# A hybrid layer on one core: fp32 projections as one plain product instead of three rounded ones

## The chip, the cores and the metric

The kernel runs on one core of a Trainium2 chip. The metric is the device time of one execution in microseconds. Before the change it is 1780.56 us, the median of 3 runs (1778.57 to 1784.09).

## What is computed

One layer with four branches over 1024 prompt tokens and 8 decode tokens (1032 columns in all), model width 1024, everything in fp32. Cut to what matters here:

```python
h = rms_norm(x, lw['norm_w'])
proj = einsum('bsd,de->bse', h, lw['w_in']) + lw['b_in']      # 1024 -> 10252
dn_qkv, dn_z, dn_b, dn_a, lru_x, lru_g, fq, fk, fv, ff, fg, mq, mg, mgate = split(proj)
# out_a: causal conv, gated delta rule;  out_b: causal conv, gated linear recurrence
# out_c: forgetting attention;           out_m: attention on a memory of 256 tokens
mk, mv = split(einsum('bmd,de->bme', rms_norm(mem), w_mem_kv))
up = einsum('bsnw,nwd->bsnd', stack([out_a, out_b, out_c, out_m]), lw['w_branch'])
merged = sum(sigmoid(mgate) * up, over the four branches)
y = x + einsum('bsd,de->bse', merged, lw['w_out'])
```

The decode tokens use caches and states in place of the prompt's own past. The outputs are y, the new keys, values, states and convolution tails.

## The kernel before, in words

**Tiles.** All projections work on transposed activations: 128 features on the partitions, 1032 tokens along the row. A weight tile is 1024 x 128 (512 KB, 8 steps k of 128 rows), for the branches 512 x 128 (4 steps). There are 80 tiles of `w_in`, 8 of `w_mem_kv` and 32 of `w_branch`, in one order fixed in `build` (line 3071) by `plan`. A step of a tile takes the 1032 tokens in three groups of 344 columns, each into its own PSUM bank; the memory tiles have one group of 256 columns. `SmallColumns` projects 12 single columns in 8 steps of the same three groups (line 643).

**Three rounded products.** TensorE is given operands of the type fp32r (rounded fp32). To keep the accuracy, each operand is split into a rounded high half and a low half, and high x high, high x low and low x high are summed in PSUM: `project_step`, line 272, the matmuls on line 282. `project` (287) runs the steps of one tile, with hooks for other work between the steps.

**The weights.** SP loads a tile into one of two raw slots (`loads`, 237). ACT writes the high half (`split_hi`, line 251), POOL the low half (`split_lo`, line 258); in the memory tiles DVE does the latter. There are two slots of each half. A load waits until the low half of the tile two before is written; ACT's high half also waits until TensorE is done with the tile two before. Where in an engine's program these splits stand is written out by hand: every stage calls `K.loads`, `K.split_hi` and `K.split_lo` up to a named tile, between its own operations.

**The activations.** `setup` (297) squares the rows of x on ACT, scales them, transposes them on TensorE (line 458, 64 calls), and writes `hH` from PSUM by ACT (line 380) and `hL` by DVE (429). The steps of the first tile are interleaved with the last transposes (`ready`, 492). The memory rows are done in the same way into `memH` and `memL` (`UnitsAndMemory`, 1477). `BranchIn` (1012) multiplies a branch by its gate (DVE, 1023) and splits it (ACT 1027, DVE 1031).

**The stages**, in order: the convolution input of the delta branch (12 tiles, `conv_tiles`), its gate (4, `gate_branch`), memory keys and values (8), the delta rule over 8 chunks with 18 gate tiles between its dependent steps (`delta_rule`), fox keys with the decode of the delta rule beside them on DVE and POOL (4, `DeltaDecode`), values (4), queries (4), the fox attention with 10 gate tiles in between (`attend`), the fox gate (4), merges of branch 2 and 0 (`Merge`, 1034), the recurrence (8, with plain fp32 products of 344 columns on line 2208), the merge of branch 1, memory queries (4), memory attention with 4 gate tiles, and the merge of branch 3 with the output. Stages are joined without a barrier except at four places; there every engine waits (line 194).

**The output** (`merge_and_output`, 1188). The activations are `merged`, split again (ACT 1271, DVE), the stationary operand is 128 tokens of them, the moving one 512 columns of `w_out`. There are 18 units (2 halves of the columns, 8 prompt tiles of tokens and the 8 decode tokens), each of 8 steps of three matmuls, line 1309. `w_out` comes in eight loads of 512 KB (1225) and is split by ACT and POOL (1252). DVE adds x (1298), SP stores y. The gates of the merges come back from DRAM into three buffers (1068).

The attention, the delta rule and the transposes use plain fp32 operands throughout; among them are the scores on line 2759 (128 to 512 columns), the values on 2781 and the recurrence's line 2208:

```python
# 2202, in a loop over 24 values of x
pe.matmul(K.ps[:, 6 + x % 2, 0:G3], self.BD[:, r, t], K.OT[:, t, g * G3:(g + 1) * G3], start=True,
          stop=True).then_inc(N["product"], 1)
```

Of the kernel before, what the change touches and what calls it, by code (L numbers as in the profile page):

```python
# [16 lines left out]
F32 = mybir.dt.float32  # L17
F32R = mybir.dt.float32r
# [27 lines left out]
RSQRT_SEED = float(0x5F3759DF)  # L46

# [77 lines left out]
class Kernel:  # L125


    def __init__(self, nc, ins, outs, ctx):
# [20 lines left out]
        at = nc.sbuf_base  # L149
        self.OT = sb("branch_in", [P, H, TOK])  # L150
        self.OT_r = self.rounded("branch_in_r", at)
        self.dn_convs = self.dn_space.enter_context(nc.sbuf_tensor("dn_conv_states", [P, 12, 24], F32))

        self.w_loaded = [sem("w_loaded0"), sem("w_loaded1")]
        self.w_hi, self.w_lo = sem("w_hi"), sem("w_lo")
# [3 lines left out]
        self.at_load = self.at_hi = self.at_lo = 0  # L159
# [37 lines left out]
    def rounded(self, name, at):  # L197

        return self.nc.alloc_sbuf_tensor_at(name, [P, H, TOK], F32R, offset=at)

    @contextmanager
    def gate_buffer(self, name):

        at = self.nc.sbuf_base
        with self.nc.sbuf_tensor(name, [P, H, TOK], F32) as G:
            yield G, self.rounded(name + "_r", at)

# [37 lines left out]
    def split_hi(self, act, upto):  # L245
        for t in range(self.at_hi, min(upto, len(self.tiles))):
            nk = self.tiles[t][1]
            act.wait_ge(self.w_loaded[t % 2], 16 * (t // 2 + 1))
            if t >= 2:
                act.wait_ge(self.tile_done, t - 1)  # L250
            act.activation(self.wH[:, t % 2, 0:nk], self.raw[:, t % 2, 0:nk], ACT.Identity).then_inc(self.w_hi, 1)  # L251
            self.at_hi = t + 1

    def split_lo(self, pool, upto):
        for t in range(self.at_lo, min(upto, len(self.tiles))):
            nk = self.tiles[t][1]
            pool.wait_ge(self.w_hi, t + 1)
            pool.tensor_tensor(self.wL[:, t % 2, 0:nk], self.raw[:, t % 2, 0:nk],  # L258
                               self.wH[:, t % 2, 0:nk].bitcast(F32), ALU.subtract).then_inc(self.w_lo, 1)
            self.at_lo = t + 1  # L260
# [11 lines left out]
    def project_step(self, pe, t, xH, xL, k, groups=3, cols=G3):  # L272

        _, nk, _, b = self.tiles[t]
        if k == 0:
            pe.wait_ge(self.w_lo, t + 1)
            before = [u for u in range(t) if self.tiles[u][3] == b]
            if before:
                pe.wait_ge(*self.emptied(before[-1]))
        for n, (w, x) in enumerate(((self.wH, xH), (self.wH, xL), (self.wL, xH))):  # L280
            for g in range(groups):
                last = pe.matmul(self.ps[:, b + g, 0:cols], w[:, t % 2, k], x[:, k, g * cols:(g + 1) * cols],  # L282
                                 start=(k == 0 and n == 0), stop=(k == nk - 1 and n == 2))
        if k == nk - 1:
            last.then_inc(self.tile_done, 1)

    def project(self, pe, t, xH, xL, groups=3, cols=G3, meanwhile=None, ahead=None):

        for k in range(self.tiles[t][1]):
            if ahead:  # L290
                ahead(k)
            self.project_step(pe, t, xH, xL, k, groups, cols)
            if meanwhile:
                meanwhile(k)


def setup(K):
# [3 lines left out]
    LOWS = [(0, 0), (0, 1)] + [x for k in range(6) for x in ((1, k), (0, k + 2))] + [(1, 6), (1, 7)]  # L301
# [3 lines left out]
    for x, part in enumerate(TURNS):  # L305
        BANK[part] = 3 + x if x < 5 else BANK[LOWS[x - 5]]
    with ExitStack() as c:
# [4 lines left out]
        NW, HS = sb("norm_cols", [P, KD]), sb("h_sample", [P, KD, NB])  # L312
# [8 lines left out]
        xT, hi, lo = K.sem("x_transposed"), K.sem("h_hi"), K.sem("h_lo")  # L321
        sample, sampleT = K.sem("h_sample_steps"), K.sem("h_sample_turned")
# [22 lines left out]
        cols = lambda g: slice(512 * g, 512 * g + 512)  # L345
        HSP = K.ps[:, 0, 0:KD * NB]

        @block.sync
        def _(sp):
# [6 lines left out]
            K.loads(sp, 1)  # L356
            for dst, src in par_dmas:
                sp.dma_start(dst, src).then_inc(par_in, 16)
            K.loads(sp, 2)
# [5 lines left out]
        def _(pool):  # L365
# [5 lines left out]
            K.split_lo(pool, 2)  # L371

        @block.scalar
        def _(act):
            a = K.A(act)

            def high(x):
                g, k = TURNS[x]
                act.wait_ge(xT, x + 1)
                act.activation(K.hH[:, k, cols(g)], psum(g, k), ACT.Identity, scale=NW[:, k:k + 1]).then_inc(hi, 1)  # L380
# [7 lines left out]
            K.split_hi(act, 1)  # L388
            act.wait_ge(nw_in, 16)
            high(0)  # L390
            high(1)
# [3 lines left out]
            for x in range(2, 5):  # L395
                high(x)
            act.wait_ge(sample, 1)
            act.activation(K.hH[:, :, SEQ:TOK], HS[:], ACT.Identity).then_inc(sample, 1)
            for x in range(5, 10):
                high(x)  # L400
            K.split_hi(act, 2)
            for x in range(10, len(TURNS)):
                high(x)
# [11 lines left out]
        def _(dve):  # L415
# [11 lines left out]
            def low(g, k):  # L427
                dve.wait_ge(hi, TURNS.index((g, k)) + 1)
                dve.scalar_tensor_tensor(K.hL[:, k, cols(g)], psum(g, k), NW[:, k:k + 1],
                                         K.hH[:, k, cols(g)].bitcast(F32), ALU.mult, ALU.subtract).then_inc(lo, 1)  # L430
# [11 lines left out]
            for x, part in enumerate(LOWS):  # L442
                low(*part)
                if x == 0:
                    dve.wait_ge(sampleT, 1)
                    dve.tensor_tensor(HS[:], HSP.rearrange("p (k b) -> p k b", b=NB),
                                      NW[:].unsqueeze(2).broadcast_to([P, KD, NB]), ALU.mult).then_inc(sample, 1)
                if x == 1:
                    dve.wait_ge(sample, 2)
                    dve.tensor_tensor(K.hL[:, :, SEQ:TOK], HS[:], K.hH[:, :, SEQ:TOK].bitcast(F32), ALU.subtract  # L450
                                      ).then_inc(sample, 1)

        def turn(pe, x):
            g, k = TURNS[x]
            if x >= 5:
                pe.wait_ge(lo, x - 4)
# [30 lines left out]
        def left(eng):  # L487
            eng.wait_ge(lo, 2 * KD)
            eng.wait_ge(tab, 4)
            eng.wait_ge(sample, 3)  # L490

        def ready(pe, k):

            if k == 0:
                pe.wait_ge(sample, 3)
            for x in range(7 + 2 * k, min(9 + 2 * k, len(TURNS))):
                turn(pe, x)
            if k == KD - 1:
                pe.wait_ge(lo, 2 * KD)
                tables(pe)  # L500
            pe.wait_ge(lo, LOWS.index((1, k)) + 1)
# [4 lines left out]
class SmallColumns:  # L506
# [7 lines left out]
    def __init__(self, K, sb):  # L514
        M = self.M
        self.K = K
        self.W, self.WH, self.WL = sb("sw", [P, KD, M]), sb("swH", [P, KD, M], F32R), sb("swL", [P, KD, M], F32R)
# [9 lines left out]
                  ("loaded", "prep", "split", "done", "z", "t1", "u", "val", "beta", "tr", "cum", "moved", "rowT",  # L527
# [51 lines left out]
    def act_split(self, act):  # L579
        N = self.N  # L580
        act.wait_ge(N["loaded"], 16 * 8)
        act.activation(self.WH[:], self.W[:], ACT.Identity).then_inc(N["split"], 1)
        act.activation(self.FAC[:], self.FAC[:], ACT.Exp).then_inc(N["split"], 1)

    def act_logits(self, act):
        N, col = self.N, self.col
        act.wait_ge(N["done"], 1)
        act.wait_ge(N["split"], 5)
# [19 lines left out]
    def dve_split(self, dve):  # L608
# [3 lines left out]
        dve.wait_ge(N["split"], 2)  # L612
        dve.tensor_tensor(self.WL[:], self.W[:], self.WH[:].bitcast(F32), ALU.subtract).then_inc(N["split"], 1)
        dve.scalar_tensor_tensor(col[:, 4:5], col[:, 0:1], col[:, 3:4], col[:, 1:2], ALU.mult, ALU.add
                                 ).then_inc(N["split"], 1)
        dve.tensor_scalar(self.FAC[:], self.FAC[:], -1.0, None, ALU.mult).then_inc(N["split"], 1)
        dve.wait_ge(N["split"], 5)
# [19 lines left out]
    def pe_logits(self, pe):  # L637
        K, N = self.K, self.N
        pe.wait_ge(N["split"], 3)
        for k in range(KD):  # L640
            for n, (w, x) in enumerate(((self.WH, K.hH), (self.WH, K.hL), (self.WL, K.hH))):
                for g in range(3):
                    last = pe.matmul(K.ps[0:self.M, 3 + g, 0:G3], w[:, k], x[:, k, g * G3:(g + 1) * G3],
                                     start=(k == 0 and n == 0), stop=(k == KD - 1 and n == 2))
# [37 lines left out]
def conv_tiles(K, t0, n, name, states, par, silu, OUT, tag, tail, masks=None, squares=0, small=False, side=None,  # L682
# [10 lines left out]
    end_lo = t0 + n + 2  # L693
# [3 lines left out]
    with ExitStack() as c:  # L697
# [12 lines left out]
        if True:  # L710
            @block.sync
            def _(sp):
                if small:
                    small.sync_loads(sp)
# [7 lines left out]
            def _(pool):  # L722
# [6 lines left out]
                if masks:  # L729
                    for x in range(15):  # L730
                        K.split_lo(pool, min(t0 + 1 + x, t0 + n))
                        masks.part(pool, x)
                K.split_lo(pool, end_lo)

            @block.scalar
            def _(act):
                if side:
                    side.conv_act(act)
                for j in range(n + 1):
                    if j < n:  # L740
                        t = t0 + j
                        K.split_hi(act, min(t + 2, end_lo))
# [14 lines left out]
                    if small and j == 0:  # L757
                        small.act_split(act)
# [13 lines left out]
                K.split_hi(act, end_lo)  # L772

            @block.vector
            def _(dve):
# [5 lines left out]
                for j in range(n + 1):  # L781
                    if small and j == 1:
                        small.dve_split(dve)
# [29 lines left out]
            def _(pe):  # L813
                for j in range(n):
                    if small and j == 3:
                        pe.wait_ge(small.N["z"], 1)
                    K.project(pe, t0 + j, K.hH, K.hL,
# [2458 lines left out]
```

## Time and profile before

| | |
|---|---|
| median of the 3 runs | 1780.56 us (1778.57 to 1784.09) |
| profiled execution, its own time | 1779.63 us |
| its span, first to last instruction | 1777.9 us |
| mean granted TensorE clock | 0.983 |
| TensorE busy | 1683.3 us, 11027 matmuls |
| DVE, ACT, POOL busy | 787.0, 533.3, 512.5 us |
| read and written in HBM | 131.38 MB, 30.22 MB |

The rows further down are from this one execution. PE is TensorE's matmuls, PEld its weight loads, DVE VectorE, ACT ScalarE, POOL GpSimd, SP SyncE, which issues the DMAs. Matmuls are pipelined, so that the length of one is more than its share of TensorE's time; the distance between the starts of two is what counts. A group's line gives its count, its busy time and mean length, and behind the bar the idle time of its engine just before it, with the instruction that ended it.

### The profile page before, as it was taken

To read this page: it belongs to the slowest core of one execution; us is meant where nothing else is said; L and a number is where in the kernel's file an instruction comes from. 1 tells how busy PE (TensorE), PEld (TensorE's weight loads), DVE (VectorE), ACT (ScalarE), POOL (GpSimd) and SP (SyncE) were. 2 spreads that over 40 slices of the span, in tenths; PEclk is the share of its full clock that TensorE was granted. 3 is DMA by queue.
4 is the path that set the end of the run, shared out by engine and by line. 5 is a ranking of instruction groups with operands and counts; after the bars stand their busy time and mean duration, and the time that the engine had idled before them with its cause. 6 is when DMAs were issued, how large, how long until landed. Compare 5 with 4: busy or idle time off the path is not lost. (4 is left out here: it accounts for less than half of the span.)

```text
span 1777.9 us, 26816 instructions
## 1 busy us (share of the span) xinstructions
PE 1683.3 (95%) x11027; PEld 1609.0 (90%) x11027; DVE 787.0 (44%) x1199; ACT 533.3 (30%) x895; POOL 512.5 (29%) x388
## 2 busy tenths in 40 slices
PE   5999998999999998899999999999999989999999
PEld 5899998999999998899889898999989988899976
DVE  5485742333333334550365511145657540744711
ACT  6223333222222222132234323221145212554300
POOL 1343325333344314511344431212211121012310
PEclk9999999999999999899999999999999999999999
DMA  4211144222222115423255341234310332433531
GB/s 135 49 39 48 48 131 134 66 66 66 54 66 66 48 48 160 142 72 92 88 165 154 104 146 66 90 96 154 84 47 14 108 96 66 142 98 114 159 94 54
DMA packets 189367, 163.21 MB, mean 92 GB/s; under 512 B 18381, under 2 KB 157056, under 8 KB 188727
## 3 DMA queue, kind: packets, MB, share of 16 engines
q1 hardware_dynamic: 189246, 161.51, 31.0%
q8 instruction: 88, 1.44, 0.3%
q14 instruction: 33, 0.26, 0.0%
HBM read 131.38 MB, written 30.22 MB: 91 GB/s over the span
## 5 line engine op out<-in xcount | busy, mean ns | idle before, releaser
L258 POOL TENSOR_TENSOR wL<-w_raw,wH 128x1024 fp32r<-128x1024 f32 (+1 forms) x114 | 247.4, 2170 | 887.6 <-ACT wH L251 887.6
L282 PE MATMUL ps<-hH,wH 128*128 128x344 f32 x1920 | 449.3, 343 | 27.0 <-POOL wL L258 11.0
L282 PE MATMUL ps<-hL,wH 128*128 128x344 f32 x1920 | 412.2, 323 | 0.0
L282 PE MATMUL ps<-hH,wL 128*128 128x344 f32 x1920 | 409.8, 322 | 0.0
L282 PEld LDWEIGHTS ps<-hH,wH 128*128 128x128 f32 x1920 | 315.1, 192 | 40.5 <-issue 23.6
L282 PEld LDWEIGHTS ps<-hL,wH 128*128 128x128 f32 x1920 | 328.3, 191 | 0.0
L282 PEld LDWEIGHTS ps<-hH,wL 128*128 128x128 f32 x1920 | 325.3, 190 | 0.0
L251 ACT ACTIVATE wH<-w_raw 128x1024 fp32r<-128x1024 f32 (+1 forms) x120 | 112.7, 939 | 124.4 <-PE ps L282 99.3
L2743 POOL TENSOR_SCALAR fa_logits<-fox_c_bc,token_scalars 128x128 f32<-128x128 f32 (+7 forms) x32 | 58.2, 1820 | 67.5 <-PE ps L2768 50.1
L2886 DVE SCALAR_TENSOR_TENSOR fa_logits<-ps,fox_rq,fa_logits 128x512 f32<-128x512 f32 (+3 forms) x48 | 28.2, 612 | 106.5 <-POOL fa_logits L2744 59.6
L1730 ACT ACTIVATE d_m<-ps 128x512 f32<-128x512 f32 x48 | 28.6, 595 | 142.3 <-PE ps L1906 142.3
L282 PE MATMUL ps<-branch_in_r,wH 128*128 128x344 f32 x288 | 61.1, 320 | 0.0
L1122 DVE SCALAR_TENSOR_TENSOR m_th<-m_th,ps 128x1032 f32<-128x1032 f32 x24 | 29.5, 1228 | 62.5 <-PE ps L282 57.6
L1803 DVE COPY_PREDICATED d_x<-dn_lo,ps 128x512 f32<-128x512 int8 x40 | 29.6, 741 | 56.2 <-PE ps L1923 56.0
L1906 PE MATMUL ps<-d_x,d_nu 128*128 128x128 f32 x384 | 51.2, 276 | 1.5 <-DVE d_x L1803 1.5
L1906 PEld LDWEIGHTS ps<-d_x,d_nu 128*128 128x128 f32 x384 | 48.4, 191 | 3.1 <-DVE d_x L1803 3.1
L2998 ACT ACTIVATE fa_pT<-ps 128x512 f32<-128x512 f32 (+3 forms) x48 | 23.4, 488 | 89.9 <-PE ps L2768 89.9
L1809 DVE COPY d_y<-ps 128x512 f32<-128x512 f32 x40 | 27.6, 690 | 51.2 <-PE ps L1912 51.2
L1298 DVE TENSOR_TENSOR m_th<-ps,m_th 128x512 f32<-128x512 f32 (+1 forms) x18 | 12.4, 691 | 83.5 <-PE ps L1309 83.5
L282 PEld LDWEIGHTS ps<-branch_in_r,wH 128*128 128x128 f32 x288 | 48.6, 188 | 0.0
L2759 PE MATMUL ps<-merged 128*128 128x512 f32 (+3 forms) x96 | 38.1, 507 | 7.6 <-DVE fa_logits L2886 7.5
L1127 DVE TENSOR_TENSOR merged<-merged,m_th 128x1032 f32<-128x1032 f32 x24 | 42.8, 1782 | 0.8
(558 smaller groups left out, 2815.2 us busy)
## 6 DMA issues: line engine op xcount, KB each, us to landing
w_raw<-in_w_in SPq DMA_DIRECT2D x80, 512.0 KB, 5.3
m_th<-gate_spill SPq DMA_DIRECT2D x28, 516.0 KB, 4.3
gate_spill<-d_gate SPq DMA_DIRECT2D x18, 516.0 KB, 3.0
fa_kv<-in_cache_fox_k SPq DMA_DIRECT2D x32, 256.0 KB, 3.1
fa_kv<-in_cache_fox_v SPq DMA_DIRECT2D x32, 256.0 KB, 3.1
w_raw<-in_w_branch SPq DMA_DIRECT2D x32, 256.0 KB, 2.9
gate_spill<-fa_gate SPq DMA_DIRECT2D x10, 516.0 KB
x_rows<-in_x_prompt SPq DMA_DIRECT2D x8, 512.0 KB, 6.5
```

The source lines that it names most:

```text
L251: act.activation(self.wH[:, t % 2, 0:nk], self.raw[:, t % 2, 0:nk], ACT.Identity).then_inc(self.w_hi, 1)
L258: pool.tensor_tensor(self.wL[:, t % 2, 0:nk], self.raw[:, t % 2, 0:nk], self.wH[:, t % 2, 0:nk].bitcast(F32), ALU.subtract).then_inc(self. ...
L282: last = pe.matmul(self.ps[:, b + g, 0:cols], w[:, t % 2, k], x[:, k, g * cols:(g + 1) * cols], start=(k == 0 and n == 0), stop=(k == nk - ...
L1122: dve.scalar_tensor_tensor(o.rearrange("p (a b) -> p a b", a=3), TH[:, d % NT].rearrange("p (a b) -> p a b", a=3), 1.0, K.psum(t), ALU.add ...
L1127: dve.tensor_tensor(K.merged[:, d], K.merged[:, d], o, ALU.add).then_inc(self.summed, 1)
L1730: act.activation(M1[:], BM, ACT.Identity).then_inc(S["m1e"], 1)
L1803: dve.copy_predicated(X[:], mb(LO[:, l]), BX).then_inc(S["upx"], 1)
L1809: dve.tensor_copy(Y[:], BY).then_inc(S["upy"], 1)
L1906: last = pe.matmul(BM[:, h], NU[:, ch % 2, h], X[:, h], start=True, stop=True)
L2743: g.do(pool.tensor_scalar(lg, C[:, 0:w], K.TK[:, t, 1, h:h + 1], None, ALU.subtract))
L2759: pe.matmul(K.ps[:, 3 + x % 2, 0:w], Q(h, slice(t * P, (t + 1) * P)), KT[:, h, a:a + w], start=True, stop=True).then_inc(N["s"], 1)
L2886: ins = dve.scalar_tensor_tensor(lg[:, a:a + m], K.ps[:, 3 + x % 2, 0:m], rq, lg[:, a:a + m], ALU.mult, ALU.subtract)
```

## The change

Weights and activations stay plain fp32, and each product is one matmul in the program. The raw slots, high and low halves go; there are six weight slots (`SLOTS = 6`), and `loads` issues each tile two tiles earlier than before (`AHEAD = 2`), after TensorE is done with the tile six before. TensorE waits for the load itself.

```diff
+SLOTS = 6
+AHEAD = SLOTS - 4
...
-        self.hH, self.hL = sb("hH", [P, KD, TOK], F32R), sb("hL", [P, KD, TOK], F32R)
-        self.raw = sb("w_raw", [P, 2, KD, P])
-        self.wH, self.wL = sb("wH", [P, 2, KD, P], F32R), sb("wL", [P, 2, KD, P], F32R)
+        self.h = sb("h", [P, KD, TOK])
+        self.w = sb("w", [P, SLOTS, KD, P])
...
-    def loads(self, sp, upto):
+    def load_tiles(self, sp, upto):
         for t in range(self.at_load, min(upto, len(self.tiles))):
             src, nk = self.tiles[t][0:2]
-            if t >= 2:
-                sp.wait_ge(self.w_lo, t - 1)
-            sp.dma_start(self.raw[:, t % 2, 0:nk], src).then_inc(self.w_loaded[t % 2], 16)
+            if t >= SLOTS:
+                sp.wait_ge(self.tile_done, t - SLOTS + 1)
+            sp.dma_start(self.w[:, t % SLOTS, 0:nk], src).then_inc(self.w_loaded[t % SLOTS], 16)
             self.at_load = t + 1
+    def loads(self, sp, upto):
+        self.load_tiles(sp, upto + AHEAD)
...
-    def project_step(self, pe, t, xH, xL, k, groups=3, cols=G3):
+    def project_step(self, pe, t, x, k, groups=3, cols=G3):
         _, nk, _, b = self.tiles[t]
         if k == 0:
-            pe.wait_ge(self.w_lo, t + 1)
+            pe.wait_ge(self.w_loaded[t % SLOTS], 16 * (t // SLOTS + 1))
...
-        for n, (w, x) in enumerate(((self.wH, xH), (self.wH, xL), (self.wL, xH))):
-            for g in range(groups):
-                last = pe.matmul(self.ps[:, b + g, 0:cols], w[:, t % 2, k], x[:, k, g * cols:(g + 1) * cols],
-                                 start=(k == 0 and n == 0), stop=(k == nk - 1 and n == 2))
+        for g in range(groups):
+            last = pe.matmul(self.ps[:, b + g, 0:cols], self.w[:, t % SLOTS, k], x[:, k, g * cols:(g + 1) * cols],
+                             start=(k == 0), stop=(k == nk - 1))
```

`split_hi` and `split_lo` are deleted, and with them every call of theirs on ACT, POOL and (memory tiles) DVE. In `setup`, ACT writes the even parts of `h` and DVE the odd ones, each one instruction a part, where ACT wrote all of `hH` and DVE all of `hL`; two weight tiles are loaded ahead of the parameter loads and two behind them, where it was one and one. The memory rows are written once, by ACT. The small columns take one product a step. `BranchIn` keeps the multiplication alone, written into the gate's buffer:

```diff
     def dve_product(self, dve, j):
...
-        dve.tensor_tensor(self.SRC[:, j], self.G[:, j], self.SRC[:, j], ALU.mult).then_inc(self.prod, 1)
-
-    def act_hi(self, act, j):
-        act.wait_ge(self.prod, j + 1)
-        act.activation(self.H[:, j], self.SRC[:, j], ACT.Identity).then_inc(self.hi, 1)
-
-    def dve_lo(self, dve, j):
-        dve.wait_ge(self.hi, j + 1)
-        dve.tensor_tensor(self.L[:, j], self.SRC[:, j], self.H[:, j].bitcast(F32), ALU.subtract).then_inc(self.lo, 1)
+        dve.tensor_tensor(self.G[:, j], self.G[:, j], self.SRC[:, j], ALU.mult).then_inc(self.prod, 1)
```

In the output, `w_out` is loaded in two halves of 2 MB during the second and third branch tile of the last merge, `merged` is the stationary operand as it is, and the factor 0.5, which ACT and DVE applied while splitting, goes into the last addition:

```diff
-                    passes = [(k, x, w) for k in ks for x, w in ((K.hH, WH), (K.hL, WH), (K.hH, WL))]
-                    for q, (k, x, w) in enumerate(passes):
-                        if u == 0 and q % 3 == 0:
-                            pe.wait_ge(lo, k + 1)
-                        last = pe.matmul(K.ps[0:n, bank(u)], x[:, k, t * P:t * P + n], w[e][:, k],
-                                         start=(begin and q == 0), stop=(end and q == len(passes) - 1))
+                    for k in ks:
+                        if u == 0:
+                            pe.wait_ge(m.summed, k + 1)
+                        last = pe.matmul(K.ps[0:n, bank(u)], K.merged[:, k, t * P:t * P + n], W[:, k, cols(e)],
+                                         start=(begin and k == ks[0]), stop=(end and k == ks[-1]))
...
-                    dve.tensor_tensor(X[0:n, u % NX], K.ps[0:n, bank(u)], X[0:n, u % NX], ALU.add).then_inc(y, 1)
+                    dve.scalar_tensor_tensor(X[0:n, u % NX], K.ps[0:n, bank(u)], 0.5, X[0:n, u % NX], ALU.mult,
+                                             ALU.add).then_inc(y, 1)
```

## Rows read from the trace of the kernel before

**Rows 1.** Page: busy us, share of the span, instructions of each engine.

```profile
PE 1683.3 (95%) x11027; PEld 1609.0 (90%) x11027; DVE 787.0 (44%) x1199; ACT 533.3 (30%) x895; POOL 512.5 (29%) x388
```

**Rows 2.** Page: busy tenths and granted clock in 40 equal slices.

```profile
PE   5999998999999998899999999999999989999999
...
PEclk9999999999999999899999999999999999999999
```

**Rows 3.** Waits of TensorE over the whole span: us in total, times, longest.

```profile
PE ps L458 <- DVE x_rows L425: 16.1, 1, 16.1
PE ps L282 <- POOL wL L258: 12.7, 5, 5.5
PE ps L282 <- PEq L194: 7.7, 2, 4.4
PE ps L2759 <- DVE fa_logits L2886: 7.5, 4, 3.8
PE ps L2326 <- ACT merged L2336: 4.9, 1, 4.9
...
PE ps L282 <- DVE wL L258: 3.6, 1, 3.6
...
PE ps L282 <- DVE c_low L1031: 2.3, 1, 2.3
```

**Rows 4.** Chain that ended last, its end: start us, us, what.

```profile
1673.85 100.08 PE ps L1309 x432
```

**Rows 5.** Groups of TensorE by line and form: xcount, busy us, mean ns.

```profile
L282 PE MATMUL ps<-hH,wH 128*128 128x344 f32 x1920 | 449.3, 343 | 27.0 <-POOL wL L258 11.0 <-PEq L194 7.7 <-ACT d_gate L1714 4.6
...
L2208 PE MATMUL ps<-branch_in,l_blocks 128*128 128x344 f32 x48 | 15.9, 454 | 2.0 <-ACT l_a L2236 2.0
...
L458 PE MATMUL ps<-ident,x_rows 128*128 128x128 f32 x64 | 11.9, 353 | 16.4 <-DVE x_rows L425 16.1 <-DVE hL L429 0.2
```

**Rows 6.** A stretch of projections: PE, PEld, DVE, ACT, POOL busy (x), clock, DMA.

```profile
1180.00:1300.00 120.00, 120.00 (x761) 119.66 (x760) 67.26 (x71) 20.47 (x26) 29.28 (x20) 1.00 0.38 112
```

**Rows 7.** First and last of 24 matmuls of a memory tile: start us, us.

```profile
255.64 0.28 PE L282 MATMUL ps<-memH,wH 128*128 128x256 f32 x1
...
258.37 0.28 PE L282 MATMUL ps<-memH,wL 128*128 128x256 f32 x1
```

**Rows 8.** Plain products in the timeline (344, 512, 256 columns); lengths min/median/max by line.

```profile
1309.96 1.32 PE L2208 MATMUL ps<-branch_in,l_blocks 128*128 128x344 f32 x4
...
930.77 1.02 PE L2759 MATMUL ps<-merged 128*128 128x512 f32 x2
...
920.36 0.60 PE L2759 MATMUL ps<-merged 128*128 128x256 f32 x2
...
L2759 PE MATMUL ps<-merged x96: 272/590/844, 873.2 to 1086.0; 128*128 128x512 f32 x48, 128*128 128x128 f32 x16, 128*128 128x256 f32 x16, 128*128 128x384 f32 x16
...
L2759 PE MATMUL ps<-mem_kv_in,branch_in x64: 377/379/631, 1508.2 to 1603.5; 128*128 128x256 f32 x64
```

**Rows 9.** Splitting on POOL; DMA issues: KB each, median us to landing.

```profile
L258 POOL TENSOR_TENSOR wL<-w_raw,wH 128x1024 fp32r<-128x1024 f32 (+1 forms) x114 | 247.4, 2170 | 887.6 <-ACT wH L251 887.6
...
w_raw<-in_w_in SPq DMA_DIRECT2D x80, 512.0 KB, 5.3
```

**Rows 10.** Stretches around waits, and the start; columns as in rows 6.

```profile
56.00:66.00 10.00, 7.34 (x37) 5.97 (x36) 8.37 (x8) 3.32 (x4) 9.07 (x9) 0.83 0.23 55
257.00:277.00 20.00, 14.60 (x97) 14.19 (x97) 6.58 (x4) 8.02 (x12) 12.59 (x11) 0.83 0.51 153
706.00:718.00 12.00, 8.87 (x40) 8.87 (x41) 11.55 (x18) 0.00 (x0) 11.43 (x9) 0.72 0.40 132
742.00:754.00 12.00, 9.71 (x53) 9.62 (x54) 7.07 (x12) 2.99 (x5) 0.00 (x0) 0.72 0.40 112
...
1167.00:1177.00 10.00, 7.91 (x41) 7.91 (x42) 2.51 (x3) 2.79 (x4) 1.27 (x1) 0.83 0.23 79
...
16.10:28.80 12.70, 8.93 (x45) 8.10 (x45) 10.19 (x23) 9.36 (x15) 2.34 (x1) 1.00 0.36 91
```

More of the change, by code:

```diff
@@ L148, in __init__ @@
         self.dn_space = ExitStack()
-        at = nc.sbuf_base
         self.OT = sb("branch_in", [P, H, TOK])
-        self.OT_r = self.rounded("branch_in_r", at)
         self.dn_convs = self.dn_space.enter_context(nc.sbuf_tensor("dn_conv_states", [P, 12, 24], F32))
-        self.w_loaded = [sem("w_loaded0"), sem("w_loaded1")]
-        self.w_hi, self.w_lo = sem("w_hi"), sem("w_lo")
+        self.w_loaded = [sem(f"w_loaded{q}") for q in range(SLOTS)]
         self.tile_done = sem("tile_done")
@@ L345, in setup, with made_upto @@
         cols = lambda g: slice(512 * g, 512 * g + 512)
+        def made_upto(eng, x):
+            for q in range(2):
+                if x >= q:
+                    eng.wait_ge(h_by[q], (x - q) // 2 + 1)
         HSP = K.ps[:, 0, 0:KD * NB]
@@ L394, in _ @@
                 act.activation(X[0:n, t], X[0:n, t], ACT.Identity, scale=RS[0:n, t:t + 1]).then_inc(by_act, 1)
[L395 to L403, printed above, removed]
+            for x in range(2, len(TURNS), 2):
+                weighted(x)
             act.wait_ge(tabT, 1)
@@ L425, in scale, with weighted @@
                 dve.tensor_scalar(X[0:n, t], X[0:n, t], RS[0:n, t:t + 1], None, ALU.mult).then_inc(by_dve, 1)
[L427 to L430, printed above, removed]
+            def weighted(x):
+                g, k = TURNS[x]
+                dve.wait_ge(xT, x + 1)
+                dve.tensor_scalar(K.h[:, k, cols(g)], psum(g, k), NW[:, k:k + 1], None, ALU.mult
+                                  ).then_inc(h_by[1], 1)
             dve.memset(SS[:], 1.0).then_inc(filled, 1)
@@ L441, in _ @@
             dve.wait_ge(nw_in, 16)
[L442 to L451, printed above, removed]
+            weighted(1)
+            dve.wait_ge(sampleT, 1)
+            dve.tensor_tensor(K.h[:, :, SEQ:TOK], HSP.rearrange("p (k b) -> p k b", b=NB),
+                              NW[:].unsqueeze(2).broadcast_to([P, KD, NB]), ALU.mult).then_inc(sample, 1)
+            for x in range(3, len(TURNS), 2):
+                weighted(x)
         def turn(pe, x):
@@ L526, in __init__ @@
         self.N = {x: K.sem("small_" + x) for x in
-                  ("loaded", "prep", "split", "done", "z", "t1", "u", "val", "beta", "tr", "cum", "moved", "rowT",
+                  ("loaded", "prep", "factor", "done", "z", "t1", "u", "val", "beta", "tr", "cum", "moved", "rowT",
                    "out", "rows_out")}
@@ L638, in pe_logits @@
         K, N = self.K, self.N
-        pe.wait_ge(N["split"], 3)
+        pe.wait_ge(N["loaded"], 16 * 8)
         for k in range(KD):
[L641 to L644, printed above, removed]
+            for g in range(3):
+                last = pe.matmul(K.ps[0:self.M, 3 + g, 0:G3], self.W[:, k], K.h[:, k, g * G3:(g + 1) * G3],
+                                 start=(k == 0), stop=(k == KD - 1))
         last.then_inc(N["done"], 1)
@@ L713, in _ @@
                 if small:
+                    K.loads(sp, t0 + 3)
                     small.sync_loads(sp)
@@ L902, in pe_last, with gate_branch @@
     def pe_last(self, pe): pass
-def gate_branch(K, t0, name, G, tag, side=None, spill=None, fetch=None, fresh=False,
-                next_by_dve=False):
+def gate_branch(K, t0, name, G, tag, side=None, spill=None, fetch=None, fresh=False):
     nc = K.nc
@@ L1012, with __init__ @@
 class BranchIn:
-    def __init__(self, K, tag, gate, SRC, LO, loaded=None):
-        self.G, self.H = gate
-        self.SRC, self.L, self.loaded = SRC, LO, loaded
-        self.prod, self.hi, self.lo = K.sem(tag + "_prod"), K.sem(tag + "_br_hi"), K.sem(tag + "_br_lo")
+    def __init__(self, K, tag, G, SRC, loaded=None):
+        self.G, self.SRC, self.loaded = G, SRC, loaded
+        self.prod = K.sem(tag + "_prod")
     def dve_product(self, dve, j):
@@ L1077, in sync, with act @@
             self.late.late_sync(sp)
-    def pool(self, pool, upto):
-        self.K.split_lo(pool, upto)
-    def act(self, act, upto, each=None):
+    def act(self, act):
         K, t0 = self.K, self.t0
-        K.split_hi(act, t0 + 2)
         self.before(act)
-        if not self.prepared:
-            for j in range(H):
-                self.br.act_hi(act, j)
         for x, d in enumerate(self.here):
@@ L1093, in act, with dve @@
                            bias=K.hbias[:, b:b + 1]).then_inc(K.evac_act, 1)
-            K.split_hi(act, t0 + x + 3)
-        for d in range(KD):
-            K.split_hi(act, min(self.branch[d] + 2, upto))
-            if self.late and d == 1:
-                self.late.late_act(act)
-            if self.nxt and 2 <= d < 2 + H:
-                self.nxt.act_hi(act, d - 2)
-            if each:
-                each(act, d)
-    def dve(self, dve, each=None):
+        if self.late:
+            self.late.late_act(act)
+    def dve(self, dve):
         K, NT, TH = self.K, self.NT, self.TH
         self.before(dve)
-        for j in range(H + 1):
-            if self.prepared:
-                break
-            if j < H:
+        for j in range(H):
+            if not self.prepared:
                 self.br.dve_product(dve, j)
-            if j:
-                self.br.dve_lo(dve, j - 1)
         for d in range(KD):
@@ L1129, in dve @@
                 self.nxt.dve_product(dve, d - 2)
-            if self.nxt and 3 <= d < 3 + H:
-                self.nxt.dve_lo(dve, d - 3)
-            if each:
-                each(dve, d)
     def pe(self, pe):
@@ L1233, in _ @@
                     load(u)
-                for e in range(5, KD):
-                    weights(e)
                 for u, (e, t) in enumerate(units):
@@ L1493, in __init__ @@
         self.M = [tmp(x, [P, 2]) for x in ("_ss", "_rs", "_tm")]
-        self.Y = {x: K.sem("mem_" + x) for x in ("in", "sq", "scaled", "tr", "hi", "lo")}
+        self.Y = {x: K.sem("mem_" + x) for x in ("in", "sq", "scaled", "tr", "made")}
         self.w = lambda k: K.par[:, PROW["mem_norm_w"] + k:PROW["mem_norm_w"] + k + 1]
@@ L1522, in left @@
         eng.wait_ge(self.N["out"], 32)
[L1523 removed]
+        eng.wait_ge(self.Y["made"], KD)
         eng.wait_ge(self.tail.stored, 32)
@@ L1546, in pe_part @@
         if (j, k) == (3, 5):
-            pe.wait_ge(self.Y["lo"], KD)
+            pe.wait_ge(self.Y["made"], KD)
             self.tail.pe(pe, 2)
@@ L1554, in pe_part @@
         if k >= 2:
-            pe.wait_ge(self.Y["lo"], k - 1)
+            pe.wait_ge(self.Y["made"], k - 1)
         for t in range(2):
@@ L1611, in late_left @@
                 eng.wait_ge(S["unit"], 1)
-        project_tiles(K, t_kv, 8, None, units.KV, "mk", x=(units.MH, units.ML), cols=MEM, by_dve=True,
-                      fresh=(units.N["out"], 32), first=(units.Y["lo"], KD), late=FirstChunk(),
+        project_tiles(K, t_kv, 8, None, units.KV, "mk", x=units.MN, cols=MEM,
+                      fresh=(units.N["out"], 32), first=(units.Y["made"], KD), late=FirstChunk(),
                       stores=[(K.emptied(t_kv + e), K.d_mkv[e], units.KV[:, e]) for e in range(8)])
@@ L2410, in _ @@
                         side.pool_part(pool, j)
-                if not by_dve:
-                    K.split_lo(pool, end + 1 if preload else end)
             @block.scalar
@@ L2457, in meanwhile @@
                             norms(pe, j - 1, range((k - 2) * TT8 // 6, (k - 1) * TT8 // 6))
-                    K.project(pe, t0 + j, xH, xL, groups=3 if row is not None else 1,
+                    K.project(pe, t0 + j, x, groups=3 if row is not None else 1,
                               cols=G3 if row is not None else cols, meanwhile=meanwhile)
```

246 lines of the change are left out of this document (67 added, 179 removed).

## The prediction, made before the change was run

> **What bounds the kernel now.** I read the views in this order. The busy table of the page comes first: TensorE is busy 1683.3 of 1777.9 us, no other engine above 787 [rows 1]. The slices of the span show that this is no average over unlike stages: after the first slice the TensorE row stands at 8 or 9 everywhere, and the granted clock at 9 [rows 2]. Then I asked who TensorE waited for: after the start-up wait of 16.1 us the longest total is 12.7 us, and the waits listed add up to little more than 60 us [rows 3]. So the span is TensorE's own work, stage after stage, and the end is too: the last 100.08 us of TensorE's part of the chain are the 432 matmuls of the output [rows 4]. Whatever the change does to the sum of TensorE's periods goes into the time nearly one for one.
>
> **The price of a product now.** A product of the projections is three rounded matmuls. The groups show 1920 for each of the three kinds over the 80 input tiles, and the branch tiles add 6912 - 5760 = 1152 [rows 5]; that is 2304 products of 344 columns. The mean duration (320 ns) is not the price, because matmuls overlap. A stretch filled by these alone started 761 in 120.00 us [rows 6]: 157.7 ns each, 473 ns a product. In the output, 432 took 100.08 us [rows 4], 231.7 ns each for 512 columns, 695 ns a product. In the memory tiles 24 matmuls of 256 columns start between 255.64 and 258.37 [rows 7], 23 periods of 118.7 ns, 356 ns a product.
>
> **The price of a plain product.** The kernel already runs plain fp32 products elsewhere, and they appear as two records for each call in the code: line 2208 is called 24 times and shows 48, while the transposes of line 458 are called 64 times and show 64 [rows 5]. Four records of line 2208, two products of exactly 344 columns, last 1.32 us together [rows 8]; one alone lasts 454 ns [rows 5], so three periods fill 866 ns: 289 ns a record, **578 ns a product**. For 512 columns, two records in 1.02 us less one median duration of 590 ns leave 430 (the record lengths in these rows mix widths, but 590 is met only at 512), 860 ns a product; for 256 columns 0.60 us less 379 ns leave 221, 442 ns a product [rows 8]. So one plain product costs more than the three rounded ones it replaces, at every width here.
>
> The page "FP8 and Floating Point Precision", section TensorE Precision Notes, in the Trainium skill says that true fp32 takes four passes through the array. By four passes against three, at 344 columns over 2.4 GHz, the estimate from that page would be 573 against 430 ns, and over 2304 products +330 us; the rows give less, because each rounded matmul carries some 14 ns over its columns and a plain record hardly any. The trace decides, and it agrees with the count of passes.
>
> **The sum on TensorE.**
> - 2304 products of 344 columns: 578 - 473 = 105 ns each, +241.9 us.
> - 24 more of 344 columns for the small columns (8 steps of three groups on line 643): +2.5 us.
> - 64 products in the memory tiles: 442 - 356 = 86 ns, +5.5 us.
> - 432 / 3 = 144 products in the output: 860 - 695 = 165 ns, +23.8 us.
>
> Together +273.7 us. There are fewer instructions (7608 matmuls become 5072), but the time per column is what counts. The weight loads go with them one for one and kept pace with rounded matmuls of 157.7 ns (761 beside 760 [rows 6]), so under a plain period of 289 they add nothing.
>
> **What comes back.** The splitting disappears from ACT (line 251), POOL (line 258, 247.4 us [rows 9]), and the DVE. None of that bounds the span; it gives back only TensorE's waits. On POOL's low half 12.7 us, on the DVE's low half of the memory weights 3.6, on the low half of the branch input 2.3 [rows 3]. The last becomes a wait for the product alone, which was done before TensorE arrived. The 4.9 us for ACT's copy of line 2336 [rows 3] lies at 739 to 744 us, where the decode side work on DVE and POOL had outlived the four fk tiles by some 3 us; those tiles grow by 32 x 315 ns = 10 us, so that cover closes the gap. Sum 23.5 us. After each of these gaps the granted clock falls: in five stretches it was 0.83, 0.83, 0.72, 0.72 and 0.83 of full over 10, 20, 12, 12 and 10 us [rows 10], that is lost time of 1.7, 3.4, 3.4, 3.4 and 1.7, together 13.6 us, which should not arise. I take both: **-37.1 us**.
>
> Unknown, each taken at zero and kept for the range: the start, 16.1 to 28.8 us, where TensorE was busy 8.9 of 12.7 [rows 10] and the activations are now written by ACT and DVE in turn (-3.8 to +2 us, since the first four weight tiles now queue around the parameter loads); the waits inside the attention stages, 7.5 us for the fox logits [rows 3] and at most as much in the smaller memory stage, whose fill work grows by a fifth, with the rest of the clock (0.983 over the span is 30 us lost, of which 16 are not yet counted): -31 to 0, since the chains themselves are not shortened. The barrier waits on the sequencer of 7.7 us stay.
>
> **Edits that cost nothing.** SP issues each weight tile two tiles earlier into six slots and waits for TensorE's tile six before; that one was long finished when the load is reached, so nothing queues behind it. A tile lands in 5.3 us [rows 9], while eight steps last 13.9 us; the memory tiles last only 3.5 us each, but they arrive ahead, and four are loaded before. If that cover is gone, eight tiles at 5.3 us against 3.5 cost 15 us at most. The output weights come as two loads of 2 MB; at 153 GB/s, the mean rate in the memory stretch [rows 10], each takes 14 us, and from the second branch tile on there are 7 x 4 x 1.73 = 48 us before the first use. Two gate fetches queue beside them with three buffers of 7 us each ahead: 0 to +8 us. The factor 0.5 moves into the DVE's last add, one instruction either way, under 6.9 us of TensorE a unit.
>
> Sum: 1779.6 + 273.7 - 37.1 = **2016 us**. The profiled execution took 1779.63 us, 0.9 less than the median shown, so I leave the figure as it is.
>
> **The rivals.**
> - *One record a product (faster).* If the new plain products were issued like the transposes, one record at 289 ns, each would fall from 473 to 289. Then TensorE loses 2304 x 184 + 24 x 184 + 64 x 135 + 144 x 265 = 475 us; less the waits that is 1268 us, more where other engines then bound. With the waits given back, the change turns out slower from a product of 344 columns at 473 + 37100/2304 = 489 ns on, and faster below. Against it: all plain products of two real operands show two records. Chance 3%.
> - *Nothing comes back.* The waits named are replaced by others (bank evacuations, stage boundaries, gate fetches): 2053, up to 2070 with the loads above. For it: after a longer stage the same chains start late too. Chance 12%.
> - *More comes back.* All attention waits and every half-clock stretch vanish: 2016 - 31 - 4 = 1981. For it: the fill between links of the chains grows. Against: the waits stand at the stage heads, where little fill is. Chance 10%.
> - *No difference*, the projections hidden elsewhere: TensorE would need free time, and has 5%. Chance 1%.
>
> The forecast itself has 74%. The range, **1988 to 2054**, holds the forecast with its bounds, most of the second rival and part of the third. About 0.3% is what a measurement of this kernel can tell from no change. Faster 3%, same 1%, slower 96%.
>
> **What would show it.** In the changed profile: two records a product, 4608 + 128 + 48 + 288 of them; a pure stretch of projection with 289 ns a record, eight-step tiles of 13.9 us; the output as 288 records in 124 us; no wait of TensorE for POOL or a low half; POOL busy some 250 us (512.5 less lines 258 and 1252 [rows 1, 9]). It would be wrong if a record ran far from 289 ns, if the records were not doubled, or if new waits for weight tiles or logits add up to more than some 20 us.

## The result, and the profile after

The changed kernel takes 1987.92 us (median) against 1780.38; the ratio is 1.1155, 95% interval 1.1127 to 1.1183. It is slower by 207.5 us. One of its four executions took 5072.16 us; the ratio leaves it out, and the median of the other three is 1987.09. The sign is as forecast and so is what bounds the kernel, but the size is not: 2016 was said, which is 236 us more than before, and the median lies 0.08 us under the range of 1988 to 2054. The profiled execution took 1988.76 us, 209.1 more than that of before.

The page of the changed kernel, its busy times and its granted clock by slices:

```profile
span 1987.1 us, 21297 instructions
...
PE 1934.6 (97%) x8491; PEld 1349.1 (68%) x8491; DVE 652.4 (33%) x1151; ACT 393.4 (20%) x733; POOL 233.4 (12%) x266
...
PE   6999999999999999999999999999999999999999
...
PEclk9999999999999999999999999999999999999999
```

TensorE has 2536 matmuls fewer than in [rows 1] and is busy 251.3 us longer. POOL, ACT and DVE lost 279, 140 and 135 us of work, and the kernel gained nothing like that from them. The groups of the projections, by line and form (count, busy us, mean ns, idle before):

```profile
L255 PE MATMUL ps<-h,w 128*128 128x344 f32 x3840 | 1182.8, 457 | 16.3 <-PEq L192 7.6 <-ACT d_gate L1573 4.6 <-ACT fa_gate L2381 2.9
L255 PE MATMUL ps<-b_m_gate,w 128*128 128x344 f32 x384 | 111.5, 452 | 0.0
```

3840 is 2 x 1920: each plain product is two records, as line 2208 was in [rows 5]. The price of a record shows in three rows: a stretch filled by projections alone (columns as in [rows 6]), the memory tiles in the timeline, and the end of the chain.

```profile
1290.00:1410.00 120.00, 120.00 (x416) 78.85 (x416) 40.80 (x53) 1.33 (x2) 1.02 (x2) 1.00 0.36 103
```

```profile
287.02 13.33 PE L255 MATMUL ps<-y_mem,w 128*128 128x256 f32 x61
```

```profile
1859.12 124.00 PE ps L1178 x288
```

416 in 120 us are 288.5 ns each, 577 a product; the weight loads now fill only two thirds of that stretch. In the memory tiles 60 periods take 13.33 us less the length of the last one, some 0.38: 216 ns. The output's 288 records take 124.00 us, 430.6 ns each, where 432 rounded ones took 100.08 [rows 4].

Then who TensorE waits for, over the whole span:

```profile
PE ps L424 <- DVE x_rows L394: 16.3, 1, 16.3
PE ps L255 <- PEq L192: 7.6, 2, 4.4
...
PE ps L255 <- ACT fa_gate L2381: 2.9, 4, 1.3
PE ps L2632 <- ACT branch_in L2855: 2.4, 1, 2.4
PE ps L2181 <- ACT merged L2191: 2.3, 1, 2.3
PE ps L2602 <- DVE ma_logits L2732: 1.8, 1, 1.8
...
PE ps L2602 <- DVE fa_logits L2729: 0.4, 1, 0.4
```

Beside [rows 3]: the waits on low halves are gone (12.7 + 3.6 + 2.3), the barriers' 7.6 stayed, ACT's copy (line 2336, now 2191) fell from 4.9 to 2.3 only, and the fox logits, which the forecast left as they were, fell from 7.5 to 0.4. No transfer of weights is waited for.

**Where the 209 us come from.** TensorE's idle time between its first and last matmul is the span less its busy time, the start-up and the 4.0 us after the last matmul: 1777.9 - 1683.3 - 16.1 - 4.0 = 74.5 us before, 1987.1 - 1934.6 - 16.3 - 4.0 = 32.2 after. The granted clock is at full or at half in the trace. Its mean gives 1777.9 x 0.017 = 30.2 us of clock lost before and, at 0.993, 13.9 after, but half-clock costs nothing while TensorE is idle anyway. Half of TensorE's busy time in the half-clock stretches, added up over the trace, is 25.1 us before and 12.8 after. Without it the busy time is 1658.1 us before and 1921.8 after. So 42.3 us of idle time and 12.4 of clock came back, and TensorE's own work at full clock grew by 251.3 + 12.4 = 263.7 us. Forecast: 273.7 of work, 23.5 and 13.6 back.

### The profile page after: what moved, and what is told of

The parts are those of the page before. It is cut to its first block and busy times, and to the rows that moved or that the text cites. A ratio compares the mean times of both kernels' runs of the same rounds, so it can differ in the third digit from the quotient of the medians.

```text
span 1987.1 us, 21297 instructions
## 1 busy us (share of the span) xinstructions
PE 1934.6 (97%) x8491; PEld 1349.1 (68%) x8491; DVE 652.4 (33%) x1151; ACT 393.4 (20%) x733; POOL 233.4 (12%) x266
## 5 line engine op out<-in xcount | busy, mean ns | idle before, releaser
L255 PE MATMUL ps<-h,w 128*128 128x344 f32 x3840 | 1182.8, 457 | 16.3 <-PEq L192 7.6
L255 PEld LDWEIGHTS ps<-h,w 128*128 128x128 f32 x3840 | 709.8, 191 | 344.7 <-issue 29.5
L1178 PE MATMUL ps<-o_w,merged 128*128 128x512 f32 (+1 forms) x288 | 124.2, 593 | 0.0
L255 PE MATMUL ps<-b_m_gate,w 128*128 128x344 f32 x384 | 111.5, 452 | 0.0
L1178 PEld LDWEIGHTS ps<-o_w,merged 128*128 128x128 f32 (+1 forms) x288 | 51.3, 179 | 72.3 <-issue 71.9
L255 PEld LDWEIGHTS ps<-b_m_gate,w 128*128 128x128 f32 x384 | 72.9, 190 | 37.9
L255 PE MATMUL ps<-c_gate,w 128*128 128x344 f32 x192 | 55.7, 452 | 0.0
L255 PE MATMUL ps<-z_gate,w 128*128 128x344 f32 x192 | 55.7, 452 | 0.0
L2841 ACT ACTIVATE fa_pT<-ps 128x512 f32<-128x512 f32 (+3 forms) x48 | 23.5, 489 | 134.8 <-PE ps L2611 134.8
L1167 DVE SCALAR_TENSOR_TENSOR m_th<-ps,m_th 128x512 f32<-128x512 f32 (+1 forms) x18 | 12.4, 690 | 109.7 <-PE ps L1178 109.7
L1778 PEld LDWEIGHTS ps<-d_m,d_y 128*128 128x128 f32 x320 | 41.6, 191 | 8.3 <-issue 1.8
L1778 PE MATMUL ps<-d_m,d_y 128*128 128x128 f32 x320 | 42.2, 275 | 0.0
```

The source lines that it names most:

```text
L255: last = pe.matmul(self.ps[:, b + g, 0:cols], self.w[:, t % SLOTS, k], x[:, k, g * cols:(g + 1) * cols], start=(k == 0), stop=(k == nk - 1))
L1178: last = pe.matmul(K.ps[0:n, bank(u)], K.merged[:, k, t * P:t * P + n], W[:, k, cols(e)], start=(begin and k == ks[0]), stop=(end and k == ...
L1778: last = pe.matmul(BX[:, h], Y[:, h], M1[:, h], start=True, stop=True)
L2841: act.activation(PT[:, u % 2, 0:k], heads(K.ps[:, TB])[:, 0:k], ACT.Identity).then_inc(N["pTe"], 1)
```

## The experiments

The open question is the idle time: 18.8 us more came back than was forecast. Two theories. **Cover:** a step between two links of a dependent chain (a transposition, a copy, an exponential) lasts 1.73 us in place of 1.42 and hides more of the chain. **Relief:** ACT, POOL and DVE no longer split, so the chains themselves end sooner. From the kernel before to the one after both changed at once; two runs change one each. Values left out or altered are named with each run.

**1. Short steps, no splitting.** The changed kernel with three rounded matmuls a product, all of one constant weight tile:

```diff
-        for g in range(groups):
-            last = pe.matmul(self.ps[:, b + g, 0:cols], self.w[:, t % SLOTS, k], x[:, k, g * cols:(g + 1) * cols],
-                             start=(k == 0), stop=(k == nk - 1))
+        x = x if groups == 1 else self.h
+        for n in range(3):
+            for g in range(groups):
+                last = pe.matmul(self.ps[:, b + g, 0:cols], self.wR[:, 0:P], x[:, k, g * cols:(g + 1) * cols],
+                                 start=(k == 0 and n == 0), stop=(k == nk - 1 and n == 2))
```

(and the same in the small columns and the output; `h` and `wR` are fp32r, written once.) The six slots and the shared writing of `h` in `setup` stay, so that they count as relief here.

> The changed kernel with three rounded matmuls a product in place of the plain one; nothing is split: one constant rounded 128x128 (128x512 in the output) stands for every weight, and the branch tiles and the output use the rows of h as activations, so the projections' values are left out. Steps are as short as before (9 matmuls, 1.42 us), the other engines as free as after. The question is who gave TensorE the 42.4 us of idle time back (74.6 before, 32.2 after, start-up apart), of which 18.6 were waits for a low half. Cover theory: the rest came back because a step became longer (1.42 to 1.73 us) and covers the chains between; then idle time here is about 74.6 - 18.6 = 56 us and the time about 1779.6 - 18.6 - 10 of half-clock = 1751. Relief theory: ACT, POOL and DVE run the chains faster without the splitting; then idle time is about 32 us and the time about 1779.6 - 42.4 - 15.3 = 1722.

Measured: 1737.74 us, ratio 0.976 to the kernel before (0.9741 to 0.9778). From its page, then its waits of TensorE:

```profile
span 1731.9 us, 26370 instructions
...
PE 1662.0 (96%) x11027; PEld 1594.5 (92%) x11027; DVE 655.5 (38%) x1151; ACT 393.7 (23%) x734; POOL 235.1 (14%) x266
```

```profile
PE ps L2189 <- ACT merged L2199: 11.9, 1, 11.9
PE ps L259 <- PEq L194: 7.6, 2, 4.4
...
PE ps L2610 <- DVE fa_logits L2737: 2.9, 1, 2.9
```

Its idle time is 1731.9 - 1662.0 - 16.1 - 3.9 = 49.9 us, and its time lies between the two expectations: neither theory alone is right. Relief took the fox logits' wait from 7.5 to 2.9. But one wait grew, that for ACT's copy at the head of the value tiles, from 4.9 to 11.9. There TensorE arrives earlier, while the decode side work of the delta rule is not finished. From SP's first fetch for it to DVE's first operation after it pass 60.7 us before (683.0 to 743.7), 58 in this run (659.2 to 717.2) and 62.7 in run 6: it depends little on the splitting. Its end is transfers. In this run POOL is done at 704.7; SP then issues eight stores of the states one behind the other (704.1 to 713.5), and ACT and DVE wait until these have landed. Among what was tried only longer steps covered it; stores issued earlier were not tried.

**2. Long steps, all splitting kept.** The kernel before with two more rounded matmuls in each step of three groups:

```diff
-                                 start=(k == 0 and n == 0), stop=(k == nk - 1 and n == 2))
+                                 start=(k == 0 and n == 0), stop=(k == nk - 1 and n == 2 and (groups == 1 or g == 2)))
+        for g in range(2 if groups == 3 else 0):
+            last = pe.matmul(self.ps[:, b + g, 0:cols], self.wH[:, t % 2, k], xH[:, k, g * cols:(g + 1) * cols],
+                             start=False, stop=(k == nk - 1))
```

> The kernel before with two more rounded matmuls (high by high, groups 0 and 1 again) in every step of three groups: 11 x 157.7 = 1735 ns a step, as long as a plain one, with all splitting kept; the products are summed once more, so their values change. 768 steps x 2 x 157.7 = 242 us more of TensorE. Cover theory: the waits inside the chains go away although the engines are as loaded as before, some 19 us of them and 5 of half-clock, and the ones on the low halves partly: about 1998 us or less, idle time under 56 us. Relief theory: nothing comes back, 2022 us, idle time about 75 us.

Measured: 1975.73 us, ratio 1.1094 (1.1072 to 1.1115). 242 us of work were added and the time rose by 195: 47 us came back although no engine had been relieved. From its page and its waits:

```profile
span 1971.9 us, 29888 instructions
...
PE 1906.9 (97%) x12563; PEld 1840.8 (93%) x12563; DVE 783.9 (40%) x1199; ACT 534.6 (27%) x895; POOL 515.4 (26%) x388
```

```profile
PE ps L282 <- POOL wL L258: 4.9, 3, 2.2
PE ps L282 <- DVE wL L258: 4.9, 2, 4.0
...
PE ps L2329 <- ACT merged L2339: 2.1, 1, 2.1
```

The wait for the fox logits is down to 0.2 us. The idle time is 1971.9 - 1906.9 - 16.3 - 4.0 = 44.7 us, with 9.8 of them on low halves, and the clock stood at 0.994 in the mean; 10.6 us of busy time were lost to it, counted as above. The cover theory holds, and more came back than it said: the waits on POOL's low halves fell from 12.7 to 4.9 and that on the branch's low half is gone, though the one on DVE's low half rose from 3.6 to 4.9.

The four kernels side by side, TensorE's idle time in us:

| | short steps, split (before) | short, unsplit (1) | long, split (2) | long, unsplit (after) |
|---|---|---|---|---|
| idle between first and last matmul | 74.5 | 49.9 | 44.7 | 32.2 |
| of it on low halves | 18.6 | 0 | 9.8 | 0 |
| of it on ACT's copy at the value tiles | 4.9 | 11.9 | 2.1 | 2.3 |
| the rest | 51.0 | 38.0 | 32.8 | 29.9 |

In the last row relief alone gives 13.0 us, cover alone 18.2, both together 21.1: they partly replace each other, as one expects if a chain that fits under its fill waits no more, whichever of the two was changed. Repeated traces differ by about 1 us: the kernel of run 4 has 33.0 us of idle time where the changed one has 32.2.

**3. One rounded matmul a product.** As run 1 with `range(1)`: a third of the projections' work.

> As the run with three unsplit rounded matmuls, but one a product: what is left is a third of the projections' work, again without their values. TensorE would need about 390 + 1240/3 + 14 = 820 us if it never waited. It shows from where on TensorE no longer bounds the kernel. Cover theory: with steps of 0.47 us the chains are open, and idle and half-clock time grow to several hundred us, 1100 to 1300 in all. Relief theory: idle time stays near 32 us and the time falls under 950.

Measured: 1270.3 us, ratio 0.7124. Its page:

```profile
span 1267.0 us, 16226 instructions
...
PE 981.9 (77%) x5955; PEld 876.1 (69%) x5955; DVE 658.3 (52%) x1151; ACT 393.9 (31%) x734; POOL 235.8 (19%) x266
```

and its longest waits of TensorE:

```profile
PE ps L2189 <- ACT merged L2199: 42.3, 4, 41.6
PE ps L1769 <- DVE d_x L1666: 28.4, 26, 3.5
PE ps L2610 <- DVE fa_logits L2737: 16.6, 5, 6.0
```

With steps of 0.47 us the chains lie open: 285 us of the span without a matmul, and a mean clock of 0.873, with 109 us of busy time lost to half-clock. The side work at the value tiles alone costs 41.6 us. So "the span is TensorE's own work" holds at 1.42 us a step and no longer at a third of it.

**4. Four slots in place of six** (`SLOTS = 4`, so `AHEAD = 0`).

> The changed kernel with 4 weight slots in place of 6, so that each load is issued where it was before the change. A tile's load has at least one whole tile of 13.9 us to land in 5.1, and the memory tiles of 3.5 us are the only place where it could be late. Both theories: 1988 us, within 5. If the six slots were what removed waits: up to 20 us more, with waits of TensorE for a DMA in the memory tiles.

Measured: 1989.16 us; the six-slot kernel had 1987.92. TensorE waits for no weight tile here either. The two extra slots change nothing that can be seen.

**5. The output alone put back to three rounded matmuls.**

```diff
-                        last = pe.matmul(K.ps[0:n, bank(u)], K.merged[:, k, t * P:t * P + n], W[:, k, cols(e)],
-                                         start=(begin and k == ks[0]), stop=(end and k == ks[-1]))
+                        for q in range(3):
+                            last = pe.matmul(K.ps[0:n, bank(u)], K.wR[:, 0:n], K.wR[:],
+                                             start=(begin and k == ks[0] and q == 0),
+                                             stop=(end and k == ks[-1] and q == 2))
```

> The changed kernel with its output part alone put back to three rounded matmuls of 512 columns (432 in place of 288), of one constant rounded tile on both sides, so that y's product is left out; nothing is split. In that part TensorE never waits, so this is the price of the plain product by itself: 288 x 429 - 432 x 231.7 = 23.5 us less, about 1964 us. If the two prices did not carry over from the single rows to a whole part (power, weight loads), the difference would be another; if the output were bound by the DVE's additions or the stores, there would be none.

Measured: 1961.07 us, 26.9 below the changed kernel's median and 26.0 below that of its three undisturbed executions. Its chain, for the same part as the 124.00 us above:

```profile
1855.88 97.96 PE ps L1182 x432
```

The part costs 26.0 us less in the trace. The price of the plain product is shown by itself, where nothing waits and nothing is split. The 432 matmuls were somewhat faster than those of [rows 4] (226.8 against 231.7 ns), 2.1 us in all, which is most of what lies between 23.5 and 26.

**6. The order of the splitting, with the three products kept.**

```diff
-    POOL_AT = ((0, 1, 2), (3, 4, 5), (6, 7), ())
+    POOL_AT = ((0,), (1, 2, 3), (4, 5, 6), (7,))
...
+                    K.loads(sp, t0 + 3)
                     small.sync_loads(sp)
```

> The kernel before, still with three rounded products, and two edits of order alone: POOL's decode states of the delta rule spread 1, 3, 3, 1 over the four fk tiles (3, 3, 2, 0 before), so that the low half of the third tile is not queued behind three states; and SP issues the third weight tile ahead of the small columns' loads (as the changed kernel does). If the waits on low halves come from the order in POOL's and SP's queues and not from splitting as such, the 5.5 us at 703 to 709 and the 2.7 at 56 go, with 3.4 and 1.7 us of half-clock: 13 us, about 1767 us. If splitting is simply too slow, the waits move to the next tile and the time stays 1780.

Measured: 1775.38 us against 1780.33, ratio 0.998 (0.9963 to 0.9997): 5 us faster where 13 were expected, an interval just clear of no change. A stretch as in the first row of [rows 10] and one around its third, then the waits:

```profile
56.00:66.00 10.00, 10.00 (x66) 6.96 (x65) 8.53 (x10) 3.02 (x3) 6.40 (x7) 1.00 0.43 105
...
703.00:718.00 15.00, 14.78 (x94) 14.50 (x93) 14.44 (x21) 2.18 (x2) 14.29 (x11) 1.00 0.32 106
```

```profile
PE ps L2327 <- ACT merged L2337: 11.3, 1, 11.3
...
PE ps L282 <- POOL wL L258: 6.9, 4, 3.2
```

Both gaps are closed and the clock stays full there, as expected; in the kernel before TensorE was busy 9.48 us of 703 to 718, with POOL as busy as here (14.28 us). But the 6 us won at 703 are lost 30 us later: the wait at the value tiles grew from 4.9 to 11.3, as in run 1. Splitting was never too slow there; its order in the queues was at fault, and behind it stood the decode side work. Over the whole span the waits moved and did not shrink: the idle time of this trace is 74.8 us, against 74.5 before. The gain of the profiled execution is in the clock (0.987 against 0.983), which varies between executions (0.978 to 0.987 in the twelve of this run), so that where the 5 us between the medians come from is open.

## Why the prediction was right and wrong

**What bounds the kernel: right.** Nearly all that was added to TensorE's work showed in the time, and 554 us less work on the other three engines did not, beyond the waits below.

**The price of the plain product: right.** Two records a product, 288.5 ns against the 289 forecast, 430.6 against 430, 216 against 221. The rival of one record a product fell with the count of 3840. The Trainium skill's page "FP8 and Floating Point Precision" (TensorE Precision Notes) has true fp32 take four passes. The trace agrees: at full clock (2.4 GHz) 577 ns for 344 columns are four columns' time for each (573 ns), in two records.

**The sum on TensorE: 273.7 forecast, 263.7 measured.** Run 1 says where the 10 us went. It has the same 11027 matmuls as the kernel before, but its busy time at full clock is 1651.1 us, not 1658.1. Its rounded matmuls are no faster: away from waits they start every 157.7 ns in both traces. Of the 7.0 us, 2.1 are the 64 transposes at the start, which in the kernel before stood at a period of 213 ns (109 elsewhere) for longer. Most of the rest are matmuls beside a wait, which count with their whole length of some 320 ns instead of the period. The forecast took the base of 1779.6 us as if it had none of this. The other 3 us are the prices: 577 in place of 578 ns at 344 columns, 432 in place of 442 in the memory tiles. From run 1's 1651.1 the measured prices lead to 1921.8, which is what the changed kernel has.

**What comes back: the step that failed.** Forecast were 37.1 us, 23.5 of idle time and 13.6 of clock; 42.3 and 12.4 came back, and the 7.0 above. The forecast sized the waits on low halves rightly (all 18.6 us gone) and took the rest at zero with the words that "the chains themselves are not shortened". Two things were wrong in that. A chain need not be shortened to cost less: what TensorE waits is the chain less its fill, and the fill grew by 0.31 us at every step, which run 2 shows to give back 18.2 us by itself. And the engines were relieved, which run 1 shows to be worth 13.0 us by itself. Together they gave 21.1. Of these 7.1 are the fox logits and 1.4 the memory attention's; the other 12.6 are a dozen or so waits of at most 2 us in other stages (the recurrence 2.0, the scaling of the decode rows at the start 1.9, the delta rule 1.5), which the forecast did not name: the full list of TensorE's waits adds up to 73 us without the start-up, not to "little more than 60". The cover of the decode side work was half right: 2.6 of the 4.9 us came back. The 27.4 us between the forecast and the profiled execution are 18.8 of idle time and 10.0 of the sum, less 1.2 of clock and 0.2 of start-up.

**The range.** The text put -31 us for the attention waits and the rest of the clock into its list of bounds, which leads to 1981 with the rival "more comes back", and then closed the range at 1988. The likeliest value stood at the pessimistic end of bounds that reach far to one side only. That the median lies just outside and the profiled execution just inside is chance; the 28 us from 2016 are not. The rival "nothing comes back" had more weight (12%) than the one that came nearest (10%), on no row but a supposition.

**Edits that cost nothing: right.** The page shows no wait for a weight tile, and run 4 shows that the extra slots do not matter. The output's two loads of 2 MB delayed nothing: in its chain the 288 records follow the last projections without a gap.

## What to carry to other kernels

On this chip three rounded fp32 matmuls (158 ns each at 344 columns) beat one plain fp32 product (two records of 289): count records and periods between starts, not matmuls in the source, before replacing a split. Where TensorE bounds and other engines prepare its operands, taking their work away is worth only the waits they cause. When the fill between the links of a dependent chain grows, take the waits in that chain as shrinking, not as fixed, small ones in every stage included (how much a single link gives back was not measured here); and check what fixed side work stands behind a wait before counting on its removal.

## What the runs showed of the hardware that was not expected

Rounded matmuls of 512 columns ran at 226.8 ns each when both operands were the same constant tile (run 5), against 231.7 in the output of before. A constant moving operand alone does not do it: in run 1 the 432 of the output took 100.08 us, as before. Nor does a constant stationary one at 344 columns: run 1's projections kept their 157.7 ns. The cause is open. And a third of the projections' matmuls, with gaps in between, ran at a mean granted clock of 0.873 (run 3), where the same kernel with three matmuls a product had 0.991 (run 1): on this kernel taking work from TensorE costs clock.
